# The last experts of a mixture-of-experts layer: extra blocks moved behind the pairs, experts 30 and 31 as a last pair whose rows stay on chip

**Trace summary.** One profiled execution on the slowest core, in us unless ns is written; L12 is line 12 of the kernel. 1 busy time (PEld: TensorE's weight loads), 2 busy tenths in 40 slices (PEclk: granted clock), 3 DMA queues, 4 the chain that ended last, 5 costly groups with the idle time before them and its releaser, 6 DMA issues.

```text
span 1671.9 us, 22739 instructions
## 1 busy us (share of the span) xinstructions
PE 1546.6 (93%) x8476; PEld 1065.4 (64%) x8476; DVE 908.2 (54%) x1571; ACT 522.1 (31%) x836; POOL 155.5 (9%) x203
## 2 busy tenths in 40 slices
PE   6999999799999989999999999899999998998985
PEld 2788888578788768787788777785343332332441
DVE  2876527687468556566787887975212121121124
ACT  3422221488143254444432476231000000000011
POOL 2000010034011000001302210210000000000003
PEclk9999999799999999999999999999999999999998
DMA  9334353102223310223444112359999999999995
GB/s 383 117 145 156 115 197 130 58 14 96 92 109 115 141 52 9 110 80 152 172 152 155 48 52 87 126 206 368 416 423 422 423 423 423 422 423 423 421 380 212
DMA packets 57619, 353.07 MB, mean 211 GB/s; under 512 B 7376, under 2 KB 7632, under 8 KB 20544
## 3 DMA queue, kind: packets, MB, share of 16 engines
q1 hardware_dynamic: 43200, 307.41, 45.9%
q0 software_dynamic: 9248, 35.63, 5.8%
q10 hardware_dynamic: 5088, 8.92, 1.4%
HBM read 332.53 MB, written 23.59 MB: 213 GB/s over the span
## 4 chain that ended last, share of the span: by engine, by line
PE 66%; DMA 14%; DVE 9%; ACT 4%; SPq 3%; issue 3%; POOL 1%; ACTq 0%; DVEq 0%; POOLq 0%
PE ps L2274 11%; PE ps L2276 11%; PE ps L2275 11%; DMA early<-in_experts 10%; PE ps L2835 8%; PE ps L2315 4%; PE ps L2855 4%; PE ps L2793 3%; SPq L708 3%; PE ps L2498 3%; PE ps L2522 2%; DMA early<-in_ada 2%; PE ps L2515 1%; PE ps L2226 1%; PE ps L2420 1%
## 5 line engine op out<-in xcount | busy, mean ns | idle before, releaser
L2274 PE MATMUL ps<-whi,xth 128*128 128x512 f32 (+1 forms) x768 | 300.1, 391 | 3.8 <-DVE xtl L1736 1.8
L2276 PE MATMUL ps<-whi,xtl 128*128 128x512 f32 (+1 forms) x768 | 296.5, 386 | 0.0
L2275 PE MATMUL ps<-wlo,xth 128*128 128x512 f32 (+1 forms) x768 | 296.1, 386 | 0.0
L2835 PE MATMUL ps<-early,xe_t 128*64 128x512 f32 x904 | 207.2, 597 | 31.1 <-DMA early<-in_experts 25.4
L2835 PEld LDWEIGHTS ps<-early,xe_t 128*64 128x64 f32 x904 | 60.9, 136 | 171.5 <-issue 105.1
L2274 PEld LDWEIGHTS ps<-whi,xth 128*128 128x128 f32 x768 | 144.8, 188 | 34.8 <-DVE xtl L1736 3.5
L2276 PEld LDWEIGHTS ps<-whi,xtl 128*128 128x128 f32 x768 | 144.6, 188 | 29.4
L2275 PEld LDWEIGHTS ps<-wlo,xth 128*128 128x128 f32 x768 | 144.9, 189 | 27.7
L2108 DVE TENSOR_TENSOR hid<-hid,ps 128x256 f32<-128x256 f32 x33 | 13.9, 421 | 251.1 <-ACT hid L1288 251.1
L1344 DVE TENSOR_TENSOR wlo<-raw,whi 128x2048 fp32r<-128x2048 f32 (+3 forms) x52 | 103.2, 1984 | 62.1 <-ACT whi L914 61.3
L1288 ACT ACTIVATE hid<-ps 128x256 f32<-128x256 f32 x33 | 12.7, 384 | 391.5 <-PE ps L2835 391.5
(11 more groups left out here) (463 smaller groups left out, 2686.3 us busy)
## 6 DMA issues: line engine op xcount, KB each, us to landing
early<-in_experts SPq DMA_DIRECT2D x128, 1024.0 KB, 26.5
raw<-in_experts SPq DMA_DIRECT2D x51, 1024.0 KB, 24.5
raw<-in_ada SPq DMA_DIRECT2D x40, 1024.0 KB, 6.5
ring<-in_experts SPq DMA_DIRECT2D x15, 1024.0 KB, 27.8
raw<-in_even SPq DMA_DIRECT2D x14, 1024.0 KB, 5.4
raw<-in_second SPq DMA_DIRECT2D x10, 1024.0 KB, 5.0
early<-in_ada SPq DMA_DIRECT2D x8, 1024.0 KB, 18.5
pair_dram<-tmp ACTq DMA_DIRECT2D x60, 128.0 KB, 6.8
```

Source lines behind the costliest of these rows:

```text
L2274: nc.tensor.matmul(v, a[0], b[0], start=first, stop=False)
L2275: nc.tensor.matmul(v, a[0], b[1], start=False, stop=False)
L2276: return nc.tensor.matmul(v, a[1], b[0], start=False, stop=last)
L2835: mm = nc.tensor.matmul(ps[SLOT * t:SLOT * t + SLOT, 4 + s, :], xe_t[:, 2 * i + k, SLOT * s:SLOT * s + SLOT], w[:, D * k + 512 * t:D * k + ...
```

**Timings so far.**

- median of 3 runs: 1672.2 us (1671.59 to 1674.89)
- the profiled execution: 1673.72 us, its span 1671.9 us
- granted TensorE clock, mean: 0.987 of full
- TensorE busy: 1546.6 us, 93%
- VectorE, ScalarE, GpSimd busy: 54%, 31%, 9%
- read and written in HBM: 332.53 and 23.59 MB
- expert blocks from the first input product to the last output product: 1153.4 to 1644.1 us

**Task.**

```python
def _hier_moe(h, ...):                    # h (512, 1024), 4 groups of 8 experts
    p_g, g_idx = top_k(softmax(h @ w_grp + b_grp), 1)
    p_e, j_idx = top_k(softmax(logits of the chosen group), 2)
    weights = p_g * (p_e / sum(p_e))      # two experts for each token
    ...
    y = (silu(x_blk @ w_gate[e]) * (x_blk @ w_up[e])) @ w_down[e]   # 1024 -> 512 -> 1024
    out[token] += y * weight

x_new = x_new + gt2 * y
return _rmsnorm(x_new, final_norm_g)
```

**Change tried.**

1. The extra blocks come right behind the 15 pairs, at least one of them (`extra` is the larger of the count and 1; without any over 64 the one run is expert 31's, and unused). They run in the loop with the gather of the next window, and GpSimd stores their rows.
2. Experts 30 and 31 are a last pair with one window of 128 rows, buffers 6 to 11 of the ring for expert 30 and 0 to 5 for expert 31. Both results stay in `y_rows`. The windows' first rows are now worked out in the kernel (`turns`).
3. The late weights are for 128 rows; their turning takes 16 transposes of 64 columns, in slot 0, and stands before the last pair; they go into two tiles, `late_t[0]` and `late_t[1]`.
4. In the last pair both input products come first, then the transposes and the output product of 30, the transposes of 31, the products with the gathered rows of tiles 0 and 1 (`early_second`), and the output product of 31, into bank 4 instead of 7. Each tile then takes four late products instead of two.
5. GpSimd starts the gathers when the extra blocks' rows have been stored.
6. `MORE` is 5: piece 4 of expert 28 is loaded ahead too, into a new buffer, issued before the first piece of expert 0. The scratch for GpSimd's descriptors is set to 4,096 bytes a partition.
7. The fill of `pair_dram` starts at block 30 and takes nine transfers instead of eight.

The core of the diff:

```diff
-WINDOWS = PAIRS + BLOCKS - SINGLE + 1
+EXTRAS = BLOCKS - EXPERTS
+WINDOWS = PAIRS + EXTRAS + 2
 PARTS = 6
-MORE = 4
+MORE = 5
...
-    plan.job("late", slot=3)
+    plan.job("late", slot=0)
...
+        more.append(sb("more4", [P, PIECE]))
...
+            sp.dma_start(more[4][:], src["experts"][SINGLE - 2, 4]).then_inc(s_more, 16)
             filled(sp, "sout", "o", NT - 1)
             for i in range(4):
                 sp.dma_start(ring[i], src["experts"][0, i]).then_inc(s_ew[i], 16)
...
+            sp.wait_ge(s_blocks, 1)
+            e = sp.value_load(blocks_i[0:1, 0:1], min_val=0, max_val=EXPERTS - 1)
             for i in range(PARTS):
                 sp.wait_ge(s_used, PARTS * (SINGLE - 4 if i < MORE else SINGLE - 2) + i + 1)
-                sp.dma_start(ring[i], src["experts"][SINGLE, i]).then_inc(s_ew[i], 16)
-            sp.wait_ge(s_blocks, 1)
-            over = sp.value_load(blocks_i[0:1, 40:41], min_val=0, max_val=BLOCKS - EXPERTS)
-            with sp.Fori(1, over + 2) as o:
+                sp.dma_start(ring[i], expert(e, i)).then_inc(s_ew[i], 16)
+            for i in range(PARTS):
+                sp.wait_ge(s_used, PARTS * (SINGLE - 1) + i + 1)
+                sp.dma_start(ring[PARTS + i], src["experts"][EXPERTS - 2, i]).then_inc(s_ew[PARTS + i], 16)
+            over = sp.value_load(blocks_i[0:1, 40:41], min_val=1, max_val=EXTRAS)
+            with sp.Fori(1, over + 1) as o:
...
-            pool.wait_ge(s_zin, 32 * over + (32 + 16 * NT))
-            pool.wait_ge(s_used, PARTS * over + PARTS * (SINGLE + 1) + 2)
+            pool.wait_ge(s_zin, 32 * over + 16 * NT)
+            pool.wait_ge(s_used, PARTS * over + PARTS * SINGLE)
...
+            with pe.Fori(0, over) as o:
                 landed = single_piece(o)
                 in_product(o + PAIRS, 0, landed)
-                if nxt:
-                    gather(o + PAIRS + 1, 0)
+                gather(o + PAIRS + 1, 0)
                 turn_hidden(o + SINGLE, 0)
...
+            last = single_piece(over)
+            pe.wait_ge(s_chosen, 2)
+            v = begin("late")
+            for s in range(2):
+                for m in range(LT):
+                    for t in range(2):
+                        mm = nc.tensor.matmul(v[halves[t], SEQ * s + P * m:SEQ * s + P * m + P],
+                                              late_rows[:, m, halves[s]], ident[:], start=True, stop=True)
+            end(mm, "late")
+            in_product(over + PAIRS, 0, last_but_one)
+            in_product(over + PAIRS, 1, last)
+            turn_hidden(over + SINGLE, 0)
+            out_product(over + SINGLE, 0, last_but_one)
+            turn_hidden(over + (SINGLE + 1), 1)
...
+            pe.wait_ge(s_ge, 2)
+            evacuated(pe, "late")
+            early_second(0)
+            early_second(1)
+            out_product(over + (SINGLE + 1), 1, last, 4)
+            pe.wait_ge(s_yev, over + (EXPERTS + 1))
+            late(0)
+            late(1)
+            early_second(2)
+            late(2)
+            early_second(3)
+            late(3)
...
-    nc = _bacc.Bacc("TRN2", target_bir_lowering=False, num_devices=1)
+    nc = _bacc.Bacc("TRN2", target_bir_lowering=False, num_devices=1, dynamic_dma_scratch_size=4096)
```

More of the change, by code:

```diff
@@ L1310, in _ @@
                 store(2 * q + 1, 1)
-            def single(o, nxt):
-                silu(o + SINGLE, 0)
-                if nxt:
[L1315 to L1319, removed]
             act.wait_ge(s_used, PARTS * (SINGLE - 2) + MORE)
@@ L1323, in _ @@
                          s_ge if m == LT - 1 else None)
-            with act.Fori(0, over + 1) as o:
-                single(o, True)
-            single(over + 1, False)
+            with act.Fori(0, over) as o:
+                silu(o + SINGLE, 0)
+                gathered(o + PAIRS + 1, 0)
+                gathered(o + PAIRS + 1, 1)
+            v = filled(act, "late")
+            own.free(nc.scalar.activation(late_t[0], v[:, 0:SEQ], ACT.Copy))
+            own(nc.scalar.activation(late_t[1], v[:, SEQ:2 * SEQ], ACT.Copy), ev("late"))
+            silu(over + SINGLE, 0)
+            silu(over + SINGLE, 1, PARTS + 2)
             for m in range(LT):
@@ L2080, in _ @@
             one_hot(0)
-            nb = BLOCKS - EXPERTS
+            extra = route[:, 24:25]
+            own(nc.vector.tensor_scalar(extra, first[:, 32:33], 1.0, None, ALU.max))
+            nb = EXTRAS + 1
             at_b = tmp[:, 1, 48:48 + nb]
@@ L2152, in _ @@
                 out_rows(2 * q + 1, 1, s_yst[1], 32 * q + 16)
-            def single(o, nxt):
+            dve.wait_ge(s_yst[0], 32 * PAIRS + 16)
+            with dve.Fori(0, over) as o:
                 hidden(o + SINGLE, 0)
@@ L2157, in single @@
                 out_rows(o + SINGLE, 0, s_zin, 32 * o + 16 * NT)
-                if nxt:
-                    turned(o + PAIRS + 1, 0)
-                    turned(o + PAIRS + 1, 1)
-                    one_hot(o + PAIRS + 2)
-            dve.wait_ge(s_yst[0], 32 * PAIRS + 16)
-            with dve.Fori(0, over + 1) as o:
-                single(o, True)
-            single(over + 1, False)
+                turned(o + PAIRS + 1, 0)
+                turned(o + PAIRS + 1, 1)
+                one_hot(o + PAIRS + 2)
             def early_first(m):
@@ L2183, in finished @@
                          s_fin)
+            hidden(over + SINGLE, 0)
+            hidden_turned(over + SINGLE, 0)
+            dve.wait_ge(s_silu, over + EXPERTS)
+            dve.wait_ge(s_used, PARTS * over + (PARTS * SINGLE + PARTS + 2))
+            nc.vector.tensor_tensor(hid[:, 1, :], hid[:, 1, :], ps[:, 5, 256:512], ALU.mult).then_inc(s_hid, 1)
+            hidden_turned(over + (SINGLE + 1), 1)
+            out_rows(over + SINGLE, 0, s_zin, 32 * over + 16 * NT, PARTS + 4)
             early_first(0)
             early_first(1)
+            out_rows(over + SINGLE, 1, s_yst[1], 32 * PAIRS + 16, 2 * PARTS, 4)
+            early_first(2)
             others(0)
-            early_first(2)
             others(1)
@@ L2911, in _, with late @@
                                      start=True, stop=False)
-                if m == 0:
-                    pe.wait_ge(s_yev, over + (SINGLE + 3))
-                for t in range(2):
-                    mm = nc.tensor.matmul(ps[:, 2 * m + t, :], late_t[halves[t], P * m:P * m + P], y_rows[halves[t], 0, :],
-                                          start=False, stop=True)
-                mm.then_inc(s_tr, 1)
+            def late(m):
+                for s in range(2):
+                    for t in range(2):
+                        mm = nc.tensor.matmul(ps[:, 2 * m + t, :], late_t[s][halves[t], P * m:P * m + P],
+                                              y_rows[halves[t], s, :], start=False, stop=s == 1)
+                mm.then_inc(s_tr, 1)
+            pe.wait_ge(s_ge, 2)
[10 more added lines that the diff above has]
+            late(3)
 def rope_tables():
```

101 lines of the change are left out of this document (50 added, 51 removed).

**Estimate beforehand.** Transfers bind up to pair 13, TensorE and its waits from pair 14; -2.8 - 7.2 - 0.5 + 2.5 = -8.0 us from the three-run median 1672.2 gives 1664.2 us, range 1660.2 to 1667.2.

**Effect.** Run time went down by 0.55%.

| | before | changed |
|---|---|---|
| median of 6 runs | 1674.35 us (1671.59 to 1675.13) | 1664.11 us (1660.45 to 1668.49) |
| ratio | | 0.9945, 95% interval 0.9931 to 0.9959 |
| profiled execution, span | 1673.72, 1671.9 us | 1663.61, 1661.9 us |
| granted TensorE clock, mean | 0.987 | 0.985 |
| first product of pair 14 | 1566.87 | 1566.88 |

The change makes the kernel faster by 0.55%. (The two medians stand 0.61% apart, 10.2 us, and the profiled spans 10.0 us; the interval holds both.) The last two rows already say that two things did it: 6.7 us lie in the stretch that the prediction argued about, and 3.3 us in one that it took for constant.

A forecast was written before the change was run, and what follows sets the result against it.

The forecast's parts named there:

- the last two blocks: Experts 30 and 31 as a last pair: input products back to back, 22.6 us instead of 29.8, so -7.2 us.
- the end: After the last output product: early gathered products save waiting, late products double; 27.3 us instead of 27.8, so -0.5 us.
- seam: Behind pair 14: extra block starts at once, late turn moves to the next gap; next product at 1611.43, -2.8 us.
- What costs nothing: Up to pair 14: fifth piece loaded ahead, table operations and ninth fill are covered; no time lost or won there.
- the term for contention: In the last pair: weights and gathers share transfers, 2 us for expert 31's fourth piece plus 0.5 for tile 1's gathers, +2.5.
- To 1671.9 the same 9.9: From the end of the addition (1662.00) to the span's end: claimed to stay 9.9 us, unchanged.
- rival 4: GpSimd's gathers: the smaller scratch allows only one transfer in flight, +14 us, 1686.2; chance 0.04.
- Rival 1: Last pair and end: weights and gathers both arrive in time, -10.5 us, 1661.7; chance 0.20.
- Rival 2: New idle stretches: TensorE's clock falls there; chance 0.09, its size not in the given text.
- Rival 3: Expert 31's last input piece stands behind the gathers, costing 13.6 us: +3.1, 1675.3; chance 0.06 including cases between.
- Rival 5: Extra blocks: the new lower bound of the count runs one block more, +9 us, 1681; chance 0.02.
- the signs that would have shown it wrong: Over 4 us wait in the last input product, pair wait at L2939, gathers over 2 us apart, products shifted before 1566.

The follow-up runs named there:

- the second profile: The changed kernel run again without any edit, against the kernel before: ratio 0.9933 (0.9915 to 0.9951), span from pair 14 to VectorE's last instruction 92.73 us.

**Why the prediction was right, and where it was not.**

**1664.2 against 1664.11 us is luck to the last 2 us.** The change was priced at -8.0 us, and it was -10.0 between the profiled spans and -10.2 between the medians. What hid this is the number that the 8.0 were taken from: the median of three runs of the kernel before was 1672.2, that of six is 1674.35, 2.15 us more. Within the -8.0 two further errors partly cancelled: the last two blocks cost 1.6 us more than priced, and the end 3.6 us less. From the two profiled spans, piece by piece:

| stretch | predicted | measured |
|---|---|---|
| up to expert 30's first product (seam) | -2.8 | -2.8 |
| from there to the end of the last output product | -1.0 | +0.6 |
| from there to the end of the last VectorE instruction | -4.2 | -4.5 |
| from there to the end of the span | 0 | -3.3 |
| sum | -8.0 | -10.0 |

- **What costs nothing, up to pair 14: right.** 1544.73 and 1566.88 against the earlier trace rows. That the piece loaded ahead is worth slack only is right too: five ahead on the kernel before left span A as it was (99.22).
- **The seam: right to 0.1 us, with one term right by luck.** 1611.43 was predicted and measured, and the seam built alone gave the same 2.7 us. But the late turn was priced from a misread row: the earlier trace rows hold eight transposes of 64 columns, since the trace splits each in two (x16), not sixteen. The sixteen of the change (x32) took 1.80 us to the next product, near the 1.58 that was put in; twice the row would have been 3.2.
- **The last two blocks: the products right, the term for contention too small.** Two input products took 1611.43 to 1627.93, 16.5 us; without waits 14.0 were predicted, so the weights cost 2.5 instead of 2 (3.65 us of waits in the second profile). The rows of tile 1 cost 1.69 instead of 0.5. Together 4.2 instead of 2.5 us. The mechanism was in part the predicted one, sharing, and both bounds (0 and 13.6) fell. But the division inside was different: "with half the rate from 1621 the fourth piece comes about 3 us late" is wrong on both counts. The slowing sets in later than assumed, and a slowed piece takes 3.6 to 3.8 us instead of 2.48, not twice as long. In exchange even undisturbed pieces came later: in the three kernels whose gathers wait, piece 4 was used 58.5 to 59.1 us after pair 14's start where 1624.4 less 1566.88, 57.5, had been estimated, and 1.3 to 1.65 us of waiting stayed with no gather in the way. The first gather was early too: it was issued at 1618.13 instead of 1619.6, 7.9 us behind the store instead of 9.28. The three engines that issue transfers have a queue each, as the bytes show: the page of before counts 307.41 MB on q1, 35.63 on q0 and 8.92 on q10, and its DMA issues add up to 307.4 MB for SP, 35.6 for GpSimd and 8.9 for ScalarE. In the runs neither the pieces nor the gathers stand behind the other, and both slow down: a piece takes up to 3.8 us instead of 2.48, a gather 12.9 (median) instead of 6.4. In size the term measured 4.2 us, and some 1.3 of it was there without the gathers.
- **The end: right to 0.3 us up to the last VectorE instruction.** "To 1671.9 the same 9.9" is the step that failed here. It took 1662.00 to 1671.9 as one constant block. It holds 3.5 us of work (3.5 again after) and 6.4 of tail, and the tail was GpSimd's drain, which the change shortened. The earlier trace rows end at VectorE's last instruction at 1665.5; the 6.4 us behind it had no row and were not asked for one.
- **The scratch: taking it for nothing but a risk failed.** It appeared in rival 4 and in the remark on a shift of addresses, both times as a cost, and its price was taken as nothing or worse. It was a gain of 3.3 us in the spans.
- **Rival 1 (all in time)** would have ended at 1661.7, and the waits rule it out; the total of the profiled spans came near its -10.5 only by the tail. **Rival 2 (clock):** not in this kernel, whose windows from 1594 to 1654 have TensorE's clock at 1.00. In the kernel before it stood at 0.50 from 1648 to 1650, behind the wait of 2.73 us and in the product that took 3.10 us instead of 1.98. It fell in a neighbour too: with four pieces ahead and the default scratch the clock stood at 0.50 from 1626 to 1629, behind a wait of 2.67 us for a piece. **Rival 3 (gathers first):** no, pieces pay 0.5 to 1.3 us each. **Rival 4 (one transfer in flight):** no, the gathers are issued 1.24 us apart and land 12.9 us later, so several are in flight at once. **Rival 5 (one block more):** no, the page counts 33 sets of silu again, as in the earlier trace rows:

```profile
L1296 ACT ACTIVATE hid<-ps 128x256 f32<-128x256 f32 x33 | 12.7, 385 | 380.1 <-PE ps L2853 380.1
```

Of the signs that would have shown it wrong, one did appear: a wait for pairs at L2939, 1.69 us. It pointed at the under-priced term and was right to. The sum looked right in spite of it. And TensorE waited for two pieces, not one (0.55 and 1.68 us; for four in the second profile).

Of the 10.0 us the seam (2.8) and the scratch (3.3) were each built alone. The remaining 3.9 us, what the last pair and the early gathers bring, are read from the two timelines and were not built apart.

**A version that is faster than before and likely faster than the changed kernel.** The changed kernel with one or both `early_second` behind the last output product measures 0.9915 to 0.9920 of before, with intervals from 0.989 to 0.9945; in the profiles its span A is up to 2.6 us shorter than the changed kernel's, and there is no wait for rows in it. The intervals overlap the changed kernel's, so that it is faster is likely from the profiles and not settled by the times. (With tile 1's product alone behind, span A is 91.20, within 1 us of the changed kernel's first profile.)

**What to carry to other kernels.**

Ask of the last microseconds what they consist of, as of any other stretch: the end of the last counted instruction and the end of the span are two things, and the records of the program's last line say which engine was waited for. When a size is changed only to make room, look where else that size is paid for; here the scratch had a price in GpSimd's final drain, 8.02 us at the default where 4,096 bytes took 2.87. And where a transfer is moved next to a stream that is just in time, price both: here the stream lost 0.5 to 1.3 us a piece and the moved transfers took twice their time, 12.9 us instead of 6.4, so order the consumer to want the moved data last.

**What the runs showed of the hardware that was not expected.**

- GpSimd's drain at the end of the program grows with `dynamic_dma_scratch_size`: 2.87 to 3.04 us at 4,096 bytes, 4.75 at 8,192, 7.94 to 8.02 at the default. Here the eight gathers of 512 KB did with 4,096 bytes: in the changed kernel their issues stand 1.24 to 1.38 us apart, where with four ahead and the default they stand 1.24 to 1.37 apart.
- The effect of the gathers on the stream begins more than 4 us after the first one's issue: pieces that land 4.2, 4.3 and (with four pieces ahead) 4.6 us behind it keep their rhythm, pieces that land 6.1 us or more behind it don't.
- TensorE's clock fell in the seam of before in two of four profiled executions. The kernel before with only the smaller scratch, windows (busy us of PE, PEld, DVE, ACT and POOL, granted clock, DMA share, GB/s):

```profile
1594.00:1596.00 2.00, 0.36 (x2) 0.20 (x4) 0.00 (x0) 1.28 (x4) 0.00 (x0) 1.00 1.01 422
...
1597.00:1598.00 1.00, 1.00 (x6) 0.40 (x4) 0.00 (x0) 0.00 (x0) 0.00 (x0) 0.50 0.60 232
...
1600.00:1601.00 1.00, 1.00 (x8) 0.40 (x6) 0.00 (x0) 0.00 (x0) 0.00 (x0) 1.00 0.92 172
```

  Behind the 2.58 us of the idle seam the engine was granted 0.50 of its clock for some 3.5 us, and the input product of the first single block took 8.78 us instead of the 7.09 of the earlier trace rows. With 8,192 bytes it was the same (8.67 us); in the profile of before and in that with five pieces ahead the same seam left the clock at 1.00. So removing the seam is worth 2.8 us in some executions and, by an estimate from these products, 4.5 in others; what that does to the medians was not tested. Their spans A (100.60 and 100.34 us) carry this and are not a cost of the scratch.
